# Attention scores: contracting the correction matmul over 64 rows instead of 128

## The chip, the cores and the metric

The kernel runs on one core of a Trainium2 chip. The metric is the device time of one execution in microseconds (us); lower is better. TensorE (PE in the profile) does the matmuls, with its weight loads shown as a row of their own (PEld); VectorE (DVE), ScalarE (ACT) and GpSimd (POOL) do the rest, and SyncE (SP) issues most transfers.

## The reference, cut to what matters

The program is a generative block for 512 tokens and 256 context tokens of width 1024: a first block (retention and mLSTM scans, then a SwiGLU layer) and a second one of four layers: latent attention (MLA), windowed attention (SWA), a long convolution (Hyena) and latent attention again. The change lies in the attention layers alone. There, for each head, and for each tile of 128 queries:

```
mla:  scores = (q_nope . k_nope + q_rope . k_rope) / sqrt(192)    # 128 + 64 features, 8 heads
swa:  scores = q . k / 8                                          # 64 features, 16 heads, grouped keys,
                                                                  # context keys and a window of 3 tiles
      p   = softmax(scores)                                       # swa: with a learned sink in the sum
      out = p @ v
```

The products are of float32 values. TensorE has a float type of shorter mantissa here (fp32r) that streams faster than plain float32, so the kernel splits most operands x into a high part (x rounded to fp32r) and a low part (x minus the high part) and sums the partial products.

## The kernel before, in words

A planner runs once and writes the whole program as a list of stages, `order`. Each engine's program goes through that list and emits its own part of every stage, with waits on semaphores that count finished stages. The order of TensorE's work is thus fixed in the list; no queue reorders it by hand.

For attention, the class `Attend` interleaves two units (a unit is a pair of 128-query score tiles, s = 0 and 1). `push` puts on the list: both `score` stages of the new unit, the pending `value` product (L1860), then the transposes of the previous unit's probabilities (`turn`, L1847), with its `value` products between them. VectorE takes the row maximum of each score tile (L2669), ScalarE the exponential (L2185), VectorE the normalisation (L2695); ScalarE copies the transposed probabilities out (L2193). In between, the planner places the projections (L1639 to L1641, the three partial products of `mm3`) of the next head. `warm` (L1650) streams throwaway products ahead of some stages.

`score` is the function that changes. A feature vector of 64 values would fill only half of the 128 rows over which a matmul contracts. So the queries are stacked: `u["q"]` in SWA and `u["qr"]` in MLA (the rotary part) hold the high part of the 64 features in rows 0 to 63 and the low part in rows 64 to 127. The keys (`k` in SWA, `KR` in MLA) hold the same 64 features twice, in rows 0 to 63 and again in rows 64 to 127: `k[0]` and `KR[0]` are the high parts, `k[1]` and `KR[1]` the low parts. One matmul of the stacked query with the high keys gives (high + low query) times high key. The matmul with the low keys gives (high + low query) times low key. It is the second one, at L1816 for MLA and at L1835 and L1837 for SWA, that the change touches. They are the last matmuls of each `score` call, and the call's semaphore increment hangs on the last of them.

MLA calls `score` with 768 keys (two parts, of 512 and 256 columns) or, for the context's queries in the first MLA layer, with 256 keys (one part). SWA calls it with the 256 context keys (L1828, L1835) and for four of six query tiles with a window of 256 or 384 keys as well (L1833, the mask by L1834, L1837).

The filter network of the Hyena layer (L1869, L1874) is the only place where a matmul uses fewer than 128 rows: its operands have 33 and 64 rows and 64 columns of weights. Those are plain float32.

Of the kernel before, what the change touches and what calls it, by code (L numbers as in the profile page):

```python
# [19 lines left out]
NC_, NX = 256, 512  # L20
# [93 lines left out]
def build_program(nc, I, O):  # L114
# [24 lines left out]
    def emptied(place):  # L139
        return place.prev.by.of(place.prev) if place.prev and place.prev.by else (pe.sem, 0)  # L140
# [114 lines left out]
    KR = (HH[:, 6, :], HL[:, 6, :])  # L255
# [119 lines left out]
    for l in range(4):  # L375
        for g, key in enumerate(("sh", "sc", "ga")):
            c0 = 24 * l + 8 * g
# [138 lines left out]
    qr, kr, pp, vbuf = Ring(2), Ring(2), Ring(5), Ring(2)  # L516
# [272 lines left out]
    for c in range(8):  # L789
        u = []  # L790
# [8 lines left out]
        if not c:  # L799
            branches()  # L800
            u = u[2:] + u[:2]
# [32 lines left out]
    for half in range(2):  # L834
        for jj in range(11):
            u = []
# [800 lines left out]
    def tensor_program(e, w):  # L1637
        def mm3(out, L, R, start, stop):
            e.matmul(out, L[0], R[0], start=start, stop=False)  # L1639
            e.matmul(out, L[0], R[1], start=False, stop=False)  # L1640
            return e.matmul(out, L[1], R[0], start=False, stop=stop)  # L1641

        def warm(place, *paced):

            w.wait_ge(*act.of("zeror"))
            w.wait_ge(*emptied(place))
            for mark, n in paced:
                wait_all(w, mark)
                for _ in range(n):
                    e.matmul(ps[:, place.i, :], zeror[:, :], onesr[:, 0:1].broadcast_to([P, 512]), start=True, stop=True)  # L1650
# [143 lines left out]
        def score(u, s, bk, sm):  # L1794
            l, h = u["l"], u["h"]
            w.wait_ge(*emptied(bk[0]))
            w.wait_ge(*emptied(bk[1]))
            base = bk[0].i * 512
            if u["kind"] == "mla":
                i = h % 2  # L1800
                q0 = u["qts"][s] * P
                w.wait_ge(*dve.of(("qr", l, h // 2)))
                w.wait_ge(*dve.of(("qn", l, h, NC_)))
                w.wait_ge(*dve.of(("kn", l, h, 0)))
                w.wait_ge(*dve.of(("kn", l, h, NC_)))
                w.wait_ge(*dve.of(("half", l, 6)))
                if q0 < NC_:
                    w.wait_ge(*dve.of(("qrc", l, h // 2)))
                    w.wait_ge(*dve.of(("qn", l, h, 0)))
                q = slice(q0, q0 + P)  # L1810
                parts = [(psf[:, base + c0:base + min(u["k1"], c0 + 512)], c0, min(u["k1"], c0 + 512)) for c0 in range(0, u["k1"], 512)]
                for o, c0, c1 in parts:
                    mm3(o, (QN[i][0][:, q], QN[i][1][:, q]), (KN[0][:, i, c0:c1], KN[1][:, i, c0:c1]), True, False)
                    e.matmul(o, u["qr"][:, q], KR[0][:, c0:c1], start=False, stop=False)
                for o, c0, c1 in parts:
                    x = e.matmul(o, u["qr"][:, q], KR[1][:, c0:c1], start=False, stop=True)  # L1816
            else:
                qt = u["qt"]
                if qt == 2 and s == 0:
                    warm(bk[0], (None, idle_before["tile", h == 0, h % 2]))  # L1820
                w.wait_ge(*dve.of(("q2", l, h)))
                w.wait_ge(*dve.of(("q2c", l, h)))
                w.wait_ge(*dve.of(("kg", l, u["grp"])))
                w.wait_ge(*dve.of(("kgc", l, u["grp"])))
                q = u["q"][:, s, qt * P:qt * P + P]
                k = u["k"]
                o = psf[:, base + 256:base + 512]
                e.matmul(o, q, k[0][:, 0:NC_], start=True, stop=False)  # L1828
                if qt >= 2:
                    w.wait_ge(*act.of("setup2"))  # L1830
                    c0, c1, m0 = u["cols"]
                    o2 = psf[:, base + 512:base + 512 + c1 - c0]
                    e.matmul(o2, q, k[0][:, c0:c1], start=True, stop=False)  # L1833
                    e.matmul(o2, identr[:, :], MSK2[:, m0:m0 + c1 - c0], start=False, stop=False)  # L1834
                x = e.matmul(o, q, k[1][:, 0:NC_], start=False, stop=True)  # L1835
                if qt >= 2:
                    x = e.matmul(o2, q, k[1][:, c0:c1], start=False, stop=True)  # L1837
            x.then_inc(*pe.up(("score", l, h, u["qt"], s), *(u["free"] if s else [])))

        def turn(u, c, n, b, p):  # L1840
# [81 lines left out]
        def inverse(m, o, f, seg, ib):  # L1922
# [5 lines left out]
            for c in range(2):  # L1928
# [9 lines left out]
        do = {"shift": shift, "zeros": zeros, "sum_squares": sum_squares, "product": product, "tokens": tokens, "r_score": r_score, "r_value": r_value,  # L1938
              "head_sq": head_sq, "ml_cols": ml_cols, "ml_max": ml_max, "m_score": m_score, "m_value": m_value, "m_den": m_den, "m_out": m_out,
              "out_sum": out_sum, "score": score, "turn": turn, "value": value, "net_in": net_in, "net_2": net_2, "filter": filter_,  # L1940
              "tab": tab, "z_turn": z_turn, "forward": forward, "inverse": inverse}
        for kind, args in order:
# [1350 lines left out]
```

## Time and profile before

| | |
|---|---|
| median of 3 runs | 3237.07 us |
| lowest, highest | 3235.46, 3245.92 us |
| profiled execution, its own time | 3235.46 us |
| its span, first to last instruction | 3233.7 us |
| mean granted TensorE clock | 0.970 |
| TensorE matmuls busy | 2957.5 us, 91% |

The span is what the trace covers; 1.8 us of the profiled execution's own time lie around it. Matmuls are pipelined: a matmul's row is longer than the distance to the next one's start, so the distances of starts tell what a matmul costs, and busy time tells it only roughly. A load (PEld) that starts while an earlier matmul streams costs nothing by itself.

### The profile page before, as it was taken

How to read it: one execution, taken by the hardware profiler on the slowest of the kernel's cores; microseconds unless marked ns; L12 is line 12 of the kernel's file. 1: busy time of each engine (PE TensorE's matmuls, PEld its weight loads, DVE VectorE, ACT ScalarE, POOL GpSimd, SP SyncE). 2: the span in 40 equal slices, each digit the busy share in tenths (PEclk: the TensorE clock that was granted, in tenths of full speed). 3: DMA queues.
4: the chain of work that ended last, by engine and by line, in shares of the span. 5: the costliest groups of instructions: out<-in, count | busy, mean ns of one | idle time of the engine just before them, and what ended most of it. 6: DMA issues, size and time to landing. Idle time of an engine off the chain costs nothing.

```text
span 3233.7 us, 36177 instructions
## 1 busy us (share of the span) xinstructions
PE 2957.5 (91%) x14524; PEld 2366.7 (73%) x14524; DVE 1836.2 (57%) x3248; ACT 1187.7 (37%) x2079; POOL 93.8 (3%) x176
## 2 busy tenths in 40 slices
PE   7999889999999999889998888999998877989997
PEld 5767658778887787777796777788875556867776
DVE  5446678877675555444635555474435667445444
ACT  4234242232222434434534444452322110454443
POOL 0000000100000100000100000011000000000000
PEclk9999989999999999999999999999998998999999
DMA  6222115645454321002220000233321210322002
GB/s 229 98 85 85 65 52 208 233 143 177 158 180 152 130 92 40 14 1 98 79 59 14 20 7 1 98 118 108 114 68 55 62 58 17 130 72 65 27 1 91
DMA packets 102880, 283.53 MB, mean 88 GB/s; under 512 B 16758, under 2 KB 34455, under 8 KB 102456
## 3 DMA queue, kind: packets, MB, share of 16 engines
q1 hardware_dynamic: 91448, 243.80, 22.7%
q0 software_dynamic: 9392, 32.48, 2.7%
q10 hardware_dynamic: 1872, 4.93, 0.4%
q8 instruction: 114, 1.87, 0.2%
q14 instruction: 54, 0.44, 0.0%
HBM read 257.05 MB, written 24.12 MB: 87 GB/s over the span
## 4 chain that ended last, share of the span: by engine, by line
PE 80%; DVE 10%; ACT 8%; issue 2%; ACTq 0%; DMA 0%; POOL 0%; SPq 0%; DVEq 0%; POOLq 0%
PE ps L1639 19%; PE ps L1641 19%; PE ps L1640 19%; PE ps L1860 4%; PE ps L1672 3%; PE ps L1918 2%; PE ps L1892 2%; ACT pt L2193 2%; PE ps L1847 2%; PE ps L1934 1%; ACT tmp L2185 1%; PE ps L1772 1%; PE ps L1881 1%; ACT tmp L2019 1%; DVE tmp L2533 1%
## 5 line engine op out<-in xcount | busy, mean ns | idle before, releaser
L1639 PE MATMUL ps<-hh,whi 128*128 128x256 f32 (+1 forms) x2424 | 915.5, 378 | 24.8 <-DVE hl L2369 14.4
L1641 PE MATMUL ps<-hh,wlo 128*128 128x256 f32 (+1 forms) x2424 | 871.5, 360 | 0.0
L1640 PE MATMUL ps<-hl,whi 128*128 128x256 f32 (+1 forms) x2424 | 871.2, 359 | 0.0
L1639 PEld LDWEIGHTS ps<-hh,whi 128*128 128x128 f32 x2424 | 459.7, 190 | 126.8 <-issue 23.5
L1640 PEld LDWEIGHTS ps<-hl,whi 128*128 128x128 f32 x2424 | 460.5, 190 | 91.2 <-issue 20.8
L1641 PEld LDWEIGHTS ps<-hh,wlo 128*128 128x128 f32 x2424 | 458.6, 189 | 71.4
L2378 DVE TENSOR_TENSOR wlo<-raw,whi 128x1024 fp32r<-128x1024 f32 x249 | 304.1, 1222 | 252.6 <-ACT whi L1996 252.2
L1996 ACT ACTIVATE whi<-raw 128x1024 fp32r<-128x1024 f32 x249 | 262.7, 1056 | 322.7 <-PE ps L1641 306.8
L1860 PE MATMUL ps<-pt,v 128*128 128x256 f32 x768 | 209.7, 395 | 17.9 <-ACT pt L2193 17.7
L2193 ACT ACTIVATE pt<-ps 128x512 f32<-128x512 f32 (+1 forms) x200 | 109.1, 578 | 275.5 <-PE ps L1847 274.9
L1860 PEld LDWEIGHTS ps<-pt,v 128*128 128x128 f32 x768 | 134.3, 193 | 46.0 <-ACT pt L2193 34.5
L2295 DVE CUSTOM_DVE_ANT_0 junk<-mb 128x1024 bf16<-128x1024 f32 x128 | 156.1, 1219 | 1.8 <-DMA mb<-in_wmod 1.4
L2669 DVE TENSOR_REDUCE sm<-ps 128x1 f32<-128x768 f32 (+3 forms) x176 | 125.0, 734 | 52.8 <-PE ps L1816 44.7
L2185 ACT ACTIVATE tmp<-ps,sm 128x768 f32<-128x768 f32 (+3 forms) x176 | 127.0, 726 | 29.0 <-DVE sm L2680 19.3
L2300 DVE CUSTOM_DVE_ANT_0 mb<-mb 128x1024 f32<-128x1024 f32 x96 | 117.6, 1225 | 3.3
L1847 PE MATMUL ps<-ident,tmp 128*128 128x128 f32 x768 | 113.5, 279 | 5.7 <-DVE tmp L2695 1.5
L1847 PEld LDWEIGHTS ps<-ident,tmp 128*128 128x128 f32 x768 | 92.9, 143 | 29.8 <-DVE tmp L2695 14.9
L1650 PE MATMUL ps<-onesr,zeror 128*128 128x512 f32 x344 | 92.9, 417 | 13.1 <-DVE hl L2369 7.5
L1672 PE MATMUL ps<-tmp,ones 128*128 128x512 f32 (+1 forms) x232 | 94.7, 534 | 9.6 <-ACT tmp L1970 9.5
L1639 PE MATMUL ps<-hh,xhi 128*128 128x512 f32 (+1 forms) x264 | 95.8, 363 | 5.2 <-DVE hl L2369 5.2
L2624 DVE TENSOR_TENSOR tmp<-tmp 128x512 f32<-128x512 f32 (+2 forms) x46 | 27.8, 603 | 122.4 <-ACT tmp L2219 122.4
L1639 PE MATMUL ps<-whi,hh 128*128 128x256 f32 x336 | 96.0, 286 | 0.0
(357 smaller groups left out, 4665.0 us busy)
## 6 DMA issues: line engine op xcount, KB each, us to landing
raw<-in_wall SPq DMA_DIRECT2D x261, 512.0 KB, 3.9
mb<-in_wmod SPq DMA_DIRECT2D x128, 512.0 KB, 3.6
xb<-xpark SPq DMA_DIRECT2D x24, 384.0 KB, 4.8
xpark<-F POOLq DMA_DIRECT2D x32, 256.0 KB, 2.3
upark<-tmp POOLq DMA_DIRECT2D x18, 384.0 KB, 2.7
u<-upark SPq DMA_DIRECT2D x24, 256.0 KB, 3.0
early<-in_wm SPq DMA_DIRECT2D x8, 512.0 KB, 5.6
early<-in_wmod POOLq DMA_DIRECT2D x8, 512.0 KB, 7.1
```

What stands on the lines that cost most here:

```text
L1639: e.matmul(out, L[0], R[0], start=start, stop=False)
L1640: e.matmul(out, L[0], R[1], start=False, stop=False)
L1641: return e.matmul(out, L[1], R[0], start=False, stop=stop)
L1672: x = e.matmul(ps[:, p.i, 0:c1 - c0], ones[:, :], TMP[:, t.i, c0:c1], start=k == 0, stop=k == nk - 1)
L1847: x = e.transpose(ps[:, b.i, o:o + P], TMP[:, u["t"][s].i, (2 * c + q) * P:(2 * c + q + 1) * P], ident[:, :])
L1860: x = e.matmul(ps[:, b.i, o:o + 256], u["v"][:, kt, :], PT[:, p.i, 256 * q:256 * q + 256], start=2 * c + q == 0, stop=2 * c + q == nk - 1)
L1996: A(WSLOT[i][0], raw[:, m % NR, :], ACT.Copy).then_inc(*whi.up(m))
L2185: x = A(TMP[:, t.i, 0:u["w"]], psf[:, c0:c0 + u["w"]], ACT.Exp, scale=u["scale"], bias=S_[:, 2 + s:3 + s], accum_out=S_[:, 4 + s:5 + s])
L2193: A(PT[:, p.i, 0:256 * n], ps[:, b.i, 0:256 * n], ACT.Copy).then_inc(*act.up(("pt", u["l"], u["h"], u["qt"], c), b))
L2295: x = e.tensor_tensor_reduce(junk[:, :], buf, cb[:, 0, :], 1.0, 0.0, ALU.mult, ALU.add, MODX[:, c:c + 1])
L2378: TT(lo, raw[:, m % NR, :], hi.bitcast(F32), ALU.subtract).then_inc(*wlo.up(m))
L2669: e.tensor_reduce(SM[:, sm.i, s:s + 1], psf[:, c0:c0 + u["w"]], AX.X, ALU.max).then_inc(*dve.up(("mx0", l, h, qt, s)))
```

## The change

The matmuls with the low part of the keys contract over rows 0 to 63 only. They then give high query times low key; the product of low query and low key is left out of the sum. Both operands are sliced to 64 partitions; the columns of weights (128), the streamed columns, the output and the accumulation stay as they are.

```diff
--- before.py
+++ after.py
@@ -1813,7 +1813,7 @@
                     mm3(o, (QN[i][0][:, q], QN[i][1][:, q]), (KN[0][:, i, c0:c1], KN[1][:, i, c0:c1]), True, False)
                     e.matmul(o, u["qr"][:, q], KR[0][:, c0:c1], start=False, stop=False)
                 for o, c0, c1 in parts:
-                    x = e.matmul(o, u["qr"][:, q], KR[1][:, c0:c1], start=False, stop=True)
+                    x = e.matmul(o, u["qr"][0:64, q], KR[1][0:64, c0:c1], start=False, stop=True)
             else:
                 qt = u["qt"]
                 if qt == 2 and s == 0:
@@ -1832,9 +1832,9 @@
                     o2 = psf[:, base + 512:base + 512 + c1 - c0]
                     e.matmul(o2, q, k[0][:, c0:c1], start=True, stop=False)
                     e.matmul(o2, identr[:, :], MSK2[:, m0:m0 + c1 - c0], start=False, stop=False)
-                x = e.matmul(o, q, k[1][:, 0:NC_], start=False, stop=True)
+                x = e.matmul(o, q[0:64, :], k[1][0:64, 0:NC_], start=False, stop=True)
                 if qt >= 2:
-                    x = e.matmul(o2, q, k[1][:, c0:c1], start=False, stop=True)
+                    x = e.matmul(o2, q[0:64, :], k[1][0:64, c0:c1], start=False, stop=True)
             x.then_inc(*pe.up(("score", l, h, u["qt"], s), *(u["free"] if s else [])))
 
         def turn(u, c, n, b, p):
```

## Rows read from the trace of the kernel before

**Rows 1.** The page, parts 1 and 4: busy time; shares of the chain that ended last.

```profile
PE 2957.5 (91%) x14524; PEld 2366.7 (73%) x14524; DVE 1836.2 (57%) x3248; ACT 1187.7 (37%) x2079; POOL 93.8 (3%) x176
...
PE 80%; DVE 10%; ACT 8%; issue 2%; ACTq 0%; DMA 0%; POOL 0%; SPq 0%; DVEq 0%; POOLq 0%
```

**Rows 2.** Busy time by stretch: us, busy us of each engine (count), granted clock, DMA share.

```profile
1240.00:1500.00 260.00, 229.09 (x1314) 195.42 (x1314) 119.73 (x230) 111.47 (x229) 0.00 (x0) 0.98 0.06 22
1700.00:2040.00 340.00, 291.42 (x1558) 240.46 (x1559) 187.62 (x494) 158.14 (x405) 0.00 (x0) 0.95 0.03 10
2960.00:3160.00 200.00, 180.46 (x1009) 153.18 (x1008) 92.27 (x150) 91.89 (x172) 0.00 (x0) 0.99 0.05 17
```

**Rows 3.** Matmuls by line and form: count, busy us, mean ns, idle before.

```profile
L1835 PE MATMUL ps<-kg,q 128*128 128x256 f32 x96 | 28.3, 295 | 0.0
L1816 PE MATMUL ps<-hl,qr 128*128 128x512 f32 x64 | 26.1, 407 | 0.0
...
L1816 PE MATMUL ps<-hl,qr 128*128 128x256 f32 x80 | 23.0, 287 | 0.0
...
L1837 PE MATMUL ps<-kg,q 128*128 128x384 f32 x32 | 12.6, 394 | 0.0
...
L1837 PE MATMUL ps<-kg,q 128*128 128x256 f32 x32 | 8.9, 279 | 0.0
```

**Rows 4.** Timeline of the first MLA layer, two changed matmuls: start us, us, engine.

```profile
1312.16 0.51 PE L1816 MATMUL ps<-hl,qr 128*128 128x512 f32 x2
1312.39 0.19 PEld L1639 LDWEIGHTS ps<-kn,hh 128*128 128x128 f32 x1
1312.51 0.40 PE L1639 MATMUL ps<-kn,hh 128*128 128x512 f32 x1
```

**Rows 5.** Matmuls by line and form, plain float ones of 512 columns.

```profile
L1791 PE MATMUL ps<-tmp,ones 128*128 128x512 f32 x8 | 4.2, 605 | 0.1
...
L1874 PE MATMUL ps<-tmp,fw 64*64 64x512 f32 x2 | 1.1, 614 | 0.0
```

**Rows 6.** Timeline around the filter network's second matmul, L1874.

```profile
2308.11 0.40 PE L1641 MATMUL ps<-hh,wlo 128*128 128x512 f32 x1
2308.44 0.19 PEld L1874 LDWEIGHTS ps<-tmp,fw 64*64 64x64 f32 x2 [0.36 <-issue]
...
2308.49 0.13 PEld L1874 LDWEIGHTS ps<-tmp,fw 64*64 64x64 f32 x1
...
2309.01 0.19 PEld L1639 LDWEIGHTS ps<-hh,whi 128*128 128x128 f32 x1 [0.38 <-issue]
...
2309.12 0.19 PEld L1640 LDWEIGHTS ps<-hl,whi 128*128 128x128 f32 x1
...
2309.23 0.28 PE L1640 MATMUL ps<-hl,whi 128*128 128x256 f32 x1
```

**Rows 7.** The chain that ended last, three of its pieces: start us, us, what.

```profile
1243.92 0.34 PE ps L1816 x2
...
2033.92 0.86 PE ps L1860 x4
...
3154.82 0.35 PE ps L1816 x2
```

**Rows 8.** Timeline in the SWA layer, between a score call and the transposes.

```profile
1859.18 0.28 PE L1837 MATMUL ps<-kg,q 128*128 128x256 f32 x1
1859.18 0.30 PEld L1860 LDWEIGHTS ps<-pt,v 128*128 128x128 f32 x2
1859.30 0.59 PE L1860 MATMUL ps<-pt,v 128*128 128x256 f32 x2
...
1860.22 0.20 PEld L1847 LDWEIGHTS ps<-ident,tmp 128*128 128x128 f32 x2 [0.32 <-DVE tmp L2695]
```

**Rows 9.** Busy time in two us of the SWA layer, columns as in rows 2.

```profile
1845.00:1847.00 2.00, 2.00 (x7) 2.00 (x8) 1.14 (x5) 0.69 (x3) 0.00 (x0) 0.50 0.00 0
```

## The prediction, made before the change was run

> **What bounds the kernel now.** I read the page first. The matmuls of TensorE are busy for 91% of the span and stand for 80% of the chain that ended last [rows 1], so the reader should see that TensorE sets the time and that work added to it shows, where the chain runs through it. Three stretches hold the attention layers in which the changed lines run: an MLA layer from 1240 us on, the SWA layer from 1700 us, a second MLA layer from 2960 us [rows 2]. In them TensorE is busy for 88%, 86% and 90% of the time, at a mean granted clock of 0.95 or more, thus mostly at 2.4 GHz.
>
> The forms of the changed lines say how many instructions are touched: L1816 runs 144 times (64 with 512 columns, 80 with 256), L1835 96 times, L1837 64 times, 304 in all [rows 3]. A call of `score` emits its changed matmuls as its last ones, one directly behind the other: two on L1816 where the keys are 768 columns wide (64 calls), one where they are 256 wide (16 calls), and L1835 with or without L1837 in the 96 calls of SWA. So there are 80 + 96 = 176 calls, each with one run of changed matmuls.
>
> The timeline shows why weight loads cost nothing today [rows 4]. Each load starts at the same moment as the matmul before its own: the load for L1639 starts at 1312.39, while the second of the two L1816 streams, and L1639 itself follows at 1312.51 without a seam. Two such changed matmuls, of 512 and 256 columns, take 0.35 us from the first's start (1312.16) to L1639's; one column thus costs 0.35 / 768 us, 512 of them 0.23 us and 256 of them 0.12 us. This is what the change puts at risk.
>
> **What the change removes.** It halves the rows (128 to 64) over which 304 matmuls contract, so the product of the low half of the queries with the low half of the keys falls out. The count of instructions, of columns streamed, of waits and of semaphore increments stays. Does a matmul of fewer rows stream faster? The only ones of fewer rows here are those of L1874 and L1869. L1874 with 64 rows and 512 columns takes 614 ns; the plain float matmul L1791 with 128 rows takes 605 ns [rows 5]. So fewer rows buy nothing in streaming, and I take 0 for the removed part. The loads of the changed matmuls get shorter at most, and they lie under other matmuls already. From this side there is nothing to win.
>
> **What the change adds.** It adds a change of the array's shape: 128 rows, then 64, then 128 again, once per call, 352 changes in all. No row of the trace has a 64*128 matmul; the nearest are the filter network's four (64*64 and 33*64), which stand alone between ordinary 128*128 matmuls [rows 6]. There:
> - Going in: the 512-column L1641 starts at 2308.11 and would stop streaming at 2308.34. The load for L1874 starts at 2308.44, not at 2308.11 where it would be prefetched. So the load waits until the array is done, 0.10 us past the stream, and then lies bare.
> - Coming out: the next load (L1639) again starts only once L1874 has left, at 2309.01, and L1640's load, which marks the true start of L1639's matmul, at 2309.12: 0.11 us of bare load.
> - Sum: without a seam the two records of L1874 would take 2 x 0.215 us (the spacing of L1860's records, 0.86 us for four [rows 7]) from 2308.34 on, and L1640 would start at 2308.34 + 0.43 + 0.12 = 2308.89. It starts at 2309.23: 0.34 us for in and out. The other three instances show the same seam.
> - L1874 loads 64 columns of weights, and its second load follows its first by 0.05 us; the changed matmuls load 128 columns, for which the rows on the way out show 0.11 us. So I add 0.06 us: **0.40 us per call**.
>
> That the gap comes from the shape and not from the number format I take from the SWA timeline: L1860 is a plain float matmul too, behind the split ones of L1837, and its load starts together with L1837 (1859.18), with no gap [rows 8]. Waits are no cause either: L1860 also has its waits, and they have passed by then. The bounds of the price are 0 (only a change of columns counts, and here the columns stay 128) and 0.40 us; 0.2 us is what is left if the array only has to empty and the loads stay prefetched. I take 0.40, since the matmuls with fewer array rows show all of it. Inside a run of two changed matmuls the second load can be prefetched, as the second of L1874's was.
>
> The Trainium skill ("TensorEngine Tiling (Array Packing)", Key Properties) says that changing the tiling mode, not merely the tile, drains TensorE, and counts 64x128 beside 128x128 as a mode. By that rule all 352 changes cost something, so the case of no change below falls away; the gaps at L1874 agree with it, and whether a change in rows alone does so no row here shows.
>
> **What of it is on the path.** I counted the runs of changed matmuls on the chain that ended last: 37 of 48 calls in the first MLA layer, 47 of 96 in SWA, 29 of 32 in the second MLA layer, 113 of 176 (the first starts at 1243.92, the last at 3154.82) [rows 7]. What follows them on the chain is TensorE again (another `score`, or L1860) in 110 cases, so going out is on the path as going in is; in 3 it is the maximum on VectorE (L2669), which saves 0.2 us each. A chain that gets longer makes the end later by all of it: 113 x 0.40 - 3 x 0.2 = 44.6 us.
>
> The other 63 calls lie beside work of the softmax. In SWA these are 49 calls. Around 1858 us TensorE has both score calls done and the two L1860 records, which start at 1859.30, have streamed by about 1859.73, and is then held by VectorE's L2695 until 1860.22, with 0.22 us of transposes between [rows 8]; of 0.5 us some 0.2 to 0.3 us is real slack, against 0.80 us for two calls. So the cover is too small, and I take half of the price: 49 x 0.20 = 10 us. For the 14 of MLA I take 0.15 us: 2 us. What gets late there is L1847, then ScalarE's copy L2193 and the next L1860.
>
> Sum: 44.6 + 10 + 2 = 56.6 us, on the profiled execution's own 3235.46 us, which is 1.6 us below the median of the runs shown: 3292 us. Nothing off the path at all gives 3280 us, everything on it (176 x 0.40 = 70.4) gives 3306 us. DMA issues, other queues and buffers keep their order; they are only delayed.
>
> **The rivals.**
> - Only the emptying costs, about 0.2 us per call, since loads are still prefetched across the change: 113 x 0.2 + 3 = 26 us, 3261 us. For it: none of rows 6 has a change of rows alone. Against it: in both directions there the load, too, starts late.
> - No change in time: keeping 128 columns is no change of shape to the array. Then all is as before, 3235 to 3240 us. For it: only 64-column rows show the gap. Against it: the gap has the same size at 33 and at 64 rows.
> - The other side, faster: 64 rows stream or sum up sooner, so each changed matmul costs half its spacing. The run on a path call is 0.35 us in MLA and some 0.23 us in SWA, by the cost of a column above; half of it in 66 and 47 calls gives 11.6 + 5.4 = 17 us, 3218 us. It decides from the point where the saving per call exceeds the seam. Against it: L1874's 614 ns.
> - A dearer seam: the clock. In SWA it is already below full (0.95), with places at half of it (0.50, the 1.2 GHz level, around 1846 us [rows 9]). If the added idle time of the array brings more of the layer to that level, SWA grows by another 10 to 30 us: 3305 to 3325 us.
>
> **How the numbers follow.** Main case 0.64 (own range 3278 to 3308), only the emptying 0.13, no change 0.12, faster 0.04, dearer 0.07. The likeliest gives 3292 us. The range 3250 to 3318 takes in the main case, the smaller seam and most of the dearer one, and leaves out no change and faster. A measurement of this kernel can tell about 0.3% (10 us) from no change; so slower has 0.64 + 0.13 + 0.07 = 0.84, same 0.12, faster 0.04.
>
> **What would show it.** In the trace after, the rows of L1816, L1835 and L1837 carry the form 64*128. The load of the first of each run starts about 0.1 us after the end of the stream before it instead of at the start of the previous matmul, and the load behind the run does so too. From L1814 to the first matmul behind the run, the distance grows by about 0.40 us. The three stretches grow by about 16, 29 and 12 us, the rest by nothing. Equal loads and equal spacing would prove me wrong at the price; the seams without the growth would prove me wrong about the cover.

## The result and the profile after

The change makes the kernel slower: 3295.96 us median (3278.24 to 3307.38, 22 runs) against 3240.62 us (3235.46 to 3245.92, 4 runs), a ratio of 1.0171, 95% interval 1.0145 to 1.0197. That is 55 us. Forecast were 56.6 us on the profiled execution, 3292 us in place of 3235.46; the one profiled after the change took 3295.2 us, 59.7 more. The engines run the same instructions in the same order; the seams between some matmuls and the granted clock differ. A seam is what goes by between two matmuls beyond the streaming of their columns.

From the page of the changed kernel, part 1 (busy time) and part 4 (shares of the chain), to be read against [rows 1]:

```profile
PE 3028.2 (92%) x14524; PEld 2386.0 (72%) x14524; DVE 1838.2 (56%) x3248; ACT 1188.4 (36%) x2079; POOL 93.7 (3%) x176
...
PE 82%; DVE 9%; ACT 7%; issue 1%; ACTq 0%; DMA 0%; POOL 0%; SPq 0%; DVEq 0%; POOLq 0%
```

TensorE's matmul rows grow by 71 us and its loads by 19, no other engine's rows by more than 2. To see where, I cut the trace at the first and the last start of a score matmul in each attention layer. First the kernel before, then the changed one (stretch, us, busy us of PE, PEld, DVE, ACT, POOL, granted clock, DMA share, GB/s):

```profile
1243.10:1481.30 238.20, 208.65 (x1204) 178.64 (x1203) 105.72 (x205) 99.96 (x209) 0.00 (x0) 0.98 0.03 10
1707.30:2033.40 326.10, 280.44 (x1521) 231.96 (x1519) 181.35 (x476) 155.26 (x397) 0.00 (x0) 0.95 0.03 9
2970.80:3154.50 183.70, 166.09 (x935) 141.50 (x934) 83.42 (x137) 81.70 (x154) 0.00 (x0) 0.99 0.04 12
```

```profile
1246.00:1502.70 256.70, 228.85 (x1204) 184.93 (x1203) 106.47 (x205) 100.07 (x209) 0.00 (x0) 0.95 0.03 10
1726.90:2080.30 353.40, 316.32 (x1522) 242.11 (x1520) 182.14 (x477) 155.66 (x397) 0.00 (x0) 0.92 0.03 8
3018.20:3213.90 195.70, 178.94 (x935) 144.24 (x934) 83.86 (x137) 81.78 (x154) 0.00 (x0) 0.98 0.04 11
```

The three stretches grow by 18.5, 27.3 and 12.0 us, 57.8 us together; forecast were about 16, 29 and 12. Between them nothing grows (226.0 and 937.4 us before, 224.2 and 937.9 after). The first stretch starts 2.9 us later, but in the attention kernels below, whose instructions ahead of it are the same, it starts anywhere between 1242.9 and 1247.9 us. Note the last-but-two column too: the granted clock falls in all three. The trace's record of the clock has its two levels, 2.4 and 1.2 GHz: the three stretches spent 10.2, 30.7 and 3.4 us at 1.2 GHz before (44.4 together) and 23.9, 54.6 and 6.8 us after (85.3).

Why each call costs shows in the timeline of the SWA layer after the change. It answers to [rows 4], where loads lie under the running matmul:

```profile
1884.78 0.34 PE L1834 MATMUL ps<-msk,identr 128*128 128x384 f32 x1
1885.04 0.18 PEld L1835 LDWEIGHTS ps<-kg,q 64*128 64x128 f32 x1 [0.25 <-issue]
1885.05 0.38 PE L1835 MATMUL ps<-kg,q 64*128 64x256 f32 x1
1885.15 0.19 PEld L1837 LDWEIGHTS ps<-kg,q 64*128 64x128 f32 x1
1885.27 0.34 PE L1837 MATMUL ps<-kg,q 64*128 64x384 f32 x1
1885.53 0.19 PEld L1828 LDWEIGHTS ps<-kg,q 128*128 128x128 f32 x1 [0.20 <-issue]
1885.54 0.39 PE L1828 MATMUL ps<-kg,q 128*128 128x256 f32 x1
1885.64 0.19 PEld L1833 LDWEIGHTS ps<-kg,q 128*128 128x128 f32 x1
1885.76 0.34 PE L1833 MATMUL ps<-kg,q 128*128 128x384 f32 x1
```

L1834's 384 columns have streamed by 1884.78 + 0.175 = 1884.95. The load of L1835 could have begun at 1884.78, under L1834; it begins at 1885.04, 0.09 us after the stream's end, and is bare for 0.11 us, until the next load can start (1885.15). Inside the run L1837's load is prefetched again. On the way out the same: L1837 has streamed by 1885.44, L1828's load begins at 1885.53 and the next one at 1885.64. From L1834's start to L1833's (1885.76) are 0.98 us, for 384 + 256 + 384 + 256 = 1280 columns, which take 0.58 us at [rows 4]'s 0.35 us for 768. The seam, in and out, is 0.40 us. It is no single case: in the 153 calls that ran at 2.4 GHz in both traces, the distance from the matmul ahead of the changed run to the second one behind it grew by 0.39 us in the median, and by almost nothing in 12 of them, where a wait had stood before.

The forms by line, against [rows 3]:

```profile
L1835 PE MATMUL ps<-kg,q 64*128 64x256 f32 x96 | 38.6, 402 | 0.0
L1816 PE MATMUL ps<-hl,qr 64*128 64x512 f32 x64 | 33.3, 520 | 0.0
...
L1816 PE MATMUL ps<-hl,qr 64*128 64x256 f32 x80 | 24.3, 304 | 0.0
...
L1837 PE MATMUL ps<-kg,q 64*128 64x384 f32 x32 | 12.6, 394 | 0.0
...
L1837 PE MATMUL ps<-kg,q 64*128 64x256 f32 x32 | 8.9, 277 | 0.0
```

L1835, always the first of its run, goes from 295 to 402 ns: the bare load is in its row. L1837, never the first, stays at 394 and at 279 against 277 ns. So 64 rows stream no faster than 128.

### The profile page after: what moved, and what is told of

It reads as the page before. It is cut to its first block, busy times and chain, and to the rows that moved or that the text cites. A ratio compares the mean times of both kernels' runs of the same rounds, so it can differ in the third digit from the quotient of the medians.

```text
span 3293.4 us, 36177 instructions
## 1 busy us (share of the span) xinstructions
PE 3028.2 (92%) x14524; PEld 2386.0 (72%) x14524; DVE 1838.2 (56%) x3248; ACT 1188.4 (36%) x2079; POOL 93.7 (3%) x176
## 4 chain that ended last, share of the span: by engine, by line
PE 82%; DVE 9%; ACT 7%; issue 1%; ACTq 0%; DMA 0%; POOL 0%; SPq 0%; DVEq 0%; POOLq 0%
PE ps L1639 19%; PE ps L1641 19%; PE ps L1640 19%; PE ps L1860 6%; PE ps L1672 3%; PE ps L1847 2%; PE ps L1918 2%; PE ps L1892 2%; PE ps L1934 1%; ACT pt L2193 1%; PE ps L1816 1%; PE ps L1772 1%; PE ps L1881 1%; ACT tmp L2019 1%; PE ps L1835 1%
## 5 line engine op out<-in xcount | busy, mean ns | idle before, releaser
L1641 PE MATMUL ps<-hh,wlo 128*128 128x256 f32 (+1 forms) x2424 | 871.2, 359 | 0.0
L1640 PE MATMUL ps<-hl,whi 128*128 128x256 f32 (+1 forms) x2424 | 870.6, 359 | 0.0
L1640 PEld LDWEIGHTS ps<-hl,whi 128*128 128x128 f32 x2424 | 460.1, 190 | 90.9 <-issue 20.8
L1641 PEld LDWEIGHTS ps<-hh,wlo 128*128 128x128 f32 x2424 | 458.3, 189 | 71.2
L1860 PE MATMUL ps<-pt,v 128*128 128x256 f32 x768 | 225.2, 417 | 15.9 <-ACT pt L2193 15.8
L1847 PE MATMUL ps<-ident,tmp 128*128 128x128 f32 x768 | 116.3, 288 | 1.5 <-DVE tmp L2695 1.5
L1847 PEld LDWEIGHTS ps<-ident,tmp 128*128 128x128 f32 x768 | 99.0, 149 | 20.4 <-DVE tmp L2695 5.1
```

The costliest lines, as they stand in the source:

```text
L1847: x = e.transpose(ps[:, b.i, o:o + P], TMP[:, u["t"][s].i, (2 * c + q) * P:(2 * c + q + 1) * P], ident[:, :])
L1860: x = e.matmul(ps[:, b.i, o:o + 256], u["v"][:, kt, :], PT[:, p.i, 256 * q:256 * q + 256], start=2 * c + q == 0, stop=2 * c + q == nk - 1)
```

## The experiments

Each ratio is to the kernel before, timed beside it. Three theories were to be told apart: the cost comes from the change of the array's shape (a price per seam), or from each matmul with fewer rows (a price per matmul), or partly from the clock.

**The two halves alone.** Only the diff's lines in `score` for SWA, or only those for MLA.

> Only the SWA layer's two low-key matmuls (L1835, L1837) contract over 64 rows; MLA is as before. Seam theory (0.40 us per call on the path, half of that beside the softmax): 96 calls cost about 28 us, ratio to before 1.009. If the price hung on something that comes once per kernel, or on the clock, the two halves of the change would not add up to its 55 us.

> Only the MLA layers' low-key matmul (L1816) contracts over 64 rows; SWA is as before. Seam theory: 80 calls cost about 28 us, ratio 1.009, with 16 us in the first MLA layer and 12 us in the second.

Measured: SWA alone 1.0083 (1.0066 to 1.0101), MLA alone 1.0095 (1.0066 to 1.0123). They add up to 1.018, the whole change is at 1.0171. SWA costs 27.2 us in its stretch, as in the whole change, with the same 54.6 us at 1.2 GHz, while the MLA layers of that kernel stay at 10.2 and 3.4 us there, as before. The MLA kernel's two layers grow by 18.7 and 16.2 us, where 16 and 12 were expected. Its second MLA layer has the very instructions of the changed kernel, but took 199.9 us, not 195.7:

```profile
2993.40:3193.30 199.90, 183.12 (x935) 147.18 (x934) 83.83 (x137) 81.80 (x154) 0.00 (x0) 0.96 0.04 11
```

Its clock is 0.96 against 0.98. TensorE spent 17.1 us of this stretch at the 1.2 GHz level, and 6.8 us in the changed kernel. So 10.3 us more at the lower level cost 4.2 us: **0.41 us for each us there**. It is measured in this layer alone; what I work out with it for the other layers is an estimate.

**Is it every matmul of fewer rows?** 96 rows, then 32 rows, then the other half of the array.

```diff
-                x = e.matmul(o, q, k[1][:, 0:NC_], start=False, stop=True)
+                x = e.matmul(o, q[0:96, :], k[1][0:96, 0:NC_], start=False, stop=True)
...
+                x = e.matmul(o, q[0:32, :], k[1][0:32, 0:NC_], start=False, stop=True)
...
+                x = e.matmul(o, q[64:128, :], k[1][64:128, 0:NC_], start=False, stop=True)
```

> All three low-key matmuls contract over 96 rows (half of the low-by-low product is left out). If the cost comes from the array being set to a half-height shape, 96 rows still need the full shape and the time is that of before (ratio 1.000, no seam at L1816 and L1835). If any operand of fewer than 128 rows costs a seam, the ratio is 1.017 as with 64 rows.

> The low-key matmuls contract over rows 0 to 31 (half of high query by low key is left out as well). If the price is that of changing the array's shape, 32 rows cost what 64 do: ratio 1.017, form 32*128, the same seam of 0.39 us. If fewer rows made the emptying or the load shorter, the ratio would be lower, 1.010 to 1.014.

> The low-key matmuls contract over rows 64 to 127 instead of 0 to 63 (high query by low key is left out, low by low is kept). If the cost is that of changing the array's shape, the half does not matter: ratio 1.017, the same seam of 0.40 us. If loads into the other half could go ahead under a running matmul, the way in or out would lose its bare 0.11 us load: ratio 1.012.

Measured: 96 rows 1.0007 (0.9996 to 1.0017), 32 rows 1.0188 (1.0172 to 1.0204), rows 64 to 127 1.0177 (1.0153 to 1.0200). With 96 rows there is no seam; L1835 and L1837 take what they took at 128 rows:

```profile
L1835 PE MATMUL ps<-kg,q 96*128 96x256 f32 x96 | 28.7, 299 | 0.0
...
L1837 PE MATMUL ps<-kg,q 96*128 96x256 f32 x32 | 9.0, 282 | 0.0
```

With 32 rows the first MLA and the SWA stretch take 256.7 and 353.3 us, those of the changed kernel to 0.1 us. So what costs is that the operand fits into half of the array or less, not how few rows it has nor which half it is in. The Trainium skill ("TensorEngine Tiling (Array Packing)", Tiling Modes) lists modes of 128, 64 and 32 rows; that 96 rows run as 128 do fits this list. The Trainium skill ("TensorE: Matmul & The Clock Gate", Why this matters for your kernels) says that a single matmul of 32 rows takes the time of one of 128: true here for its streaming (L1837 with 256 columns takes 276 ns with 32 rows, 279 with 128), and by that alone the change would have cost nothing.

**More seams with the same matmuls, and fewer.** In the split kernels each low-key matmul follows its own part's high-key ones, in MLA (below) and likewise in SWA; in the merged kernels the low-key matmuls of both calls of a unit stand together behind the second (`low` in the diff emits those of one call). Each has a twin with 128 rows for the order alone.

```diff
                     e.matmul(o, u["qr"][:, q], KR[0][:, c0:c1], start=False, stop=False)
-                for o, c0, c1 in parts:
-                    x = e.matmul(o, u["qr"][:, q], KR[1][:, c0:c1], start=False, stop=True)
+                    x = e.matmul(o, u["qr"][0:64, q], KR[1][0:64, c0:c1], start=False, stop=True)
```

```diff
-            x.then_inc(*pe.up(("score", l, h, u["qt"], s), *(u["free"] if s else [])))
+            if s == 0:
+                pending.append(low)
+            else:
+                pending.pop()().then_inc(*pe.up(("score", l, h, u["qt"], 0)))
+                low().then_inc(*pe.up(("score", l, h, u["qt"], 1), *u["free"]))
```

> 64 rows as in the change, but each low-key matmul stands right behind its own part's high-key ones, so that the 64 MLA calls with 768 keys and the 64 SWA calls with a window have two runs of 64-row matmuls instead of one: 176 + 128 = 304 seam pairs. Seam theory: 0.31 us effective per pair (55 / 176) gives 55 + 40 = 95 us over before, ratio 1.029. If the cost went with the number of 64-row matmuls (304 in both) the time would be that of the change, ratio 1.017.

> The order of the split kernel with 128 rows everywhere: the control for the order alone. Seam theory: no seam, ratio 1.000. If the order itself costs (another bank between the parts), it shows here.

> 64 rows, but the low-key matmuls of both score calls of a unit stand together behind the second call: 88 seam pairs instead of 176. Seam theory: half of the change's 55 us, about 28 us over before, ratio 1.0085, plus what the later end of the first call costs (next control). If the cost went with the 304 matmuls, 1.017.

> The order of the merged kernel with 128 rows: the control. The first score call of a unit ends about 0.7 to 1.2 us later, and with it VectorE's first maximum; where the chain goes through that maximum it costs, which I expect at 0 to 5 us, ratio 1.000 to 1.002.

Measured: split 1.0396 (1.0370 to 1.0422), its twin 0.9995 (0.9982 to 1.0008); merged 1.0126 (1.0107 to 1.0144), its twin 1.0034 (1.0021 to 1.0048). A price per matmul is ruled out: 304 matmuls of 64 rows in all three, and 30, 55 and 130 us. The merged pair differs by 0.0092 or 30 us for 88 seams, as expected; its order costs 11 us by itself, more than the 5 I had allowed. In the MLA layers the two merged kernels spent the same time at 1.2 GHz (10.2 us in each layer), and there the 64 rows cost 8.4 and 5.5 us for 24 and 16 seams: 0.35 us each with no part of the clock in it. In SWA they cost 19.6 us for 48 seams, with 24 us more at 1.2 GHz. The split kernel cost 130 us, where I expected 95. The stretches say why:

```profile
1246.40:1531.70 285.30, 259.02 (x1205) 195.20 (x1203) 106.81 (x205) 100.34 (x209) 0.00 (x0) 0.88 0.03 9
...
3073.30:3292.90 219.60, 204.43 (x937) 152.60 (x935) 84.26 (x137) 81.97 (x154) 0.00 (x0) 0.91 0.03 10
```

The clock falls to 0.88 and 0.91 in the MLA layers (68 and 38 us at 1.2 GHz, against 10 and 3 before). The first grows by 47.1 us; by the 0.41 above, 58 us more at the lower level account for about 24 of them, and 80 seams for the other 23, 0.29 us each. By this estimate seams cost once as time and once more through the clock.

**The same array time without a seam.** All matmuls have 128 rows, and each score call streams throwaway columns instead.

```diff
+                for n in (256, 256, 256):
+                    e.matmul(psf[:, base + 256:base + 256 + n], zeror[:, :], onesr[:, 0:1].broadcast_to([P, n]), start=False, stop=False)
                 for o, c0, c1 in parts:
                     x = e.matmul(o, u["qr"][:, q], KR[1][:, c0:c1], start=False, stop=True)
```

> No matmul of 64 rows. In place of the seam each of the 176 score calls streams three throwaway 128-row matmuls of 256 columns (zero weights, added to the scores' bank) ahead of its low-key run: 3 x 0.117 = 0.35 us of array time per call, against the 0.39 us of the seam, but as streaming instead of idling. In the change the array's time at the half clock grew as well (MLA 1 from 10 to 24 us, SWA from 38 to 58 us). If the clock bears part of the change's 55 us, as I now think (about 15 us), this kernel costs about 0.35/0.39 x 40 = 36 us and its time at half clock is that of before; MLA 1 grows by 12, SWA by 17, the second MLA by 10 us. If the clock plays no part and the loss is all array time, it costs 0.35/0.39 x 55 = 50 us with SWA growing by 24 us.

Measured: 1.0104 (1.0089 to 1.0119), 34 us. The three throwaway matmuls take 0.34 us (1878.61 to 1878.95), and the clock does not fall:

```profile
1878.61 0.50 PE L1838 MATMUL ps<-onesr,zeror 128*128 128x256 f32 x3
1878.95 0.28 PE L1839 MATMUL ps<-kg,q 128*128 128x256 f32 x1
```

```profile
1246.60:1495.30 248.70, 221.07 (x1346) 193.17 (x1345) 106.35 (x205) 99.98 (x209) 0.00 (x0) 0.99 0.03 10
1720.70:2059.70 339.00, 299.41 (x1807) 261.30 (x1807) 181.66 (x477) 154.86 (x397) 0.00 (x0) 0.96 0.03 9
2998.40:3191.60 193.20, 176.62 (x1028) 152.05 (x1027) 84.22 (x137) 81.69 (x154) 0.00 (x0) 0.99 0.04 12
```

The stretches grow by 10.5, 12.9 and 9.5 us, 32.9 together, where 12, 17 and 10 were expected, and have 10 us less at 1.2 GHz than before (34.1 against 44.4), worth 4.2 us. The expectation's 38 and 58 us at the lower clock in SWA are 31 and 55: the record of the clock has to be counted from the first row's start, which comes 10.4 us into it. So 37 us of delay come from 176 x 0.34 = 60 us of added array time: 62% gets through. At 0.40 us per call this would be 0.62 x 70.4 = 44 us. The changed kernel's 57.8 us with 41 us more at 1.2 GHz (85.3 against 44.4), worth 16.8 us, leave 41.0 us. The two lie 3 us apart. The clock's part is an estimate from the rate above, not isolated by a run of its own.

**The price in a dense stretch.** In the projections, one throwaway matmul in the middle of 253 products, with 64 or with 128 rows.

```diff
+                if k == 4 and a == g.groups[0][0]:
+                    e.matmul(ps[:, p.i, 0:256], zeror[0:64, :], onesr[0:64, 0:1].broadcast_to([64, 256]), start=False, stop=False)
                 x = mm3(ps[:, p.i, 0:b - a], L, R, k == 0, k == g.nk - 1)
```

> Attention as before. In the projections, where TensorE streams densely, 253 of the products get one throwaway matmul of 64 rows and 256 columns (zero weights) in their middle: 253 seam pairs with nothing of another engine to hide them. Against its twin with 128 rows: 253 x 0.40 = 101 us more (ratio 1.031 between the two) if the price of 0.40 us per pair holds; 253 x 0.20 = 51 us if only the emptying were paid.

> The twin: the same 253 throwaway matmuls with 128 rows. They cost their streaming alone, 253 x 0.12 = 30 us over before, ratio 1.009.

Measured: 1.0378 (1.0357 to 1.0399) against 1.0057 (1.0035 to 1.0078). The difference of 0.032 is 104 us, 0.41 us per seam, at nearly the same clock (0.972 and 0.973, 190 and 177 us at 1.2 GHz in the whole span). By the 0.41 above those 13 us are worth 5, which leaves 0.39 us per seam. The twin itself costs 18 us, less than the 30 expected, but it has 19 us less at 1.2 GHz than the kernel before (196), worth 8 us by the same rate; 26 us are close to 253 times the 0.11 us that a throwaway matmul takes below. The timelines, with 64 rows and then with 128:

```profile
1556.39 0.40 PE L1641 MATMUL ps<-hh,wlo 128*128 128x512 f32 x1
1556.72 0.18 PEld L1699 LDWEIGHTS ps<-onesr,zeror 64*128 64x128 f32 x1 [0.36 <-DVE hl L2621]
...
1557.02 0.19 PEld L1639 LDWEIGHTS ps<-hh,whi 128*128 128x128 f32 x1
...
1557.24 0.28 PE L1640 MATMUL ps<-hl,whi 128*128 128x256 f32 x1
```

```profile
1504.82 0.39 PE L1641 MATMUL ps<-hh,wlo 128*128 128x512 f32 x1
1504.82 0.19 PEld L1699 LDWEIGHTS ps<-onesr,zeror 128*128 128x128 f32 x1
1505.05 0.27 PE L1699 MATMUL ps<-onesr,zeror 128*128 128x256 f32 x1
...
1505.16 0.28 PE L1639 MATMUL ps<-hh,whi 128*128 128x256 f32 x1
...
1505.28 0.28 PE L1640 MATMUL ps<-hl,whi 128*128 128x256 f32 x1
```

From L1641 to L1640 it takes 0.85 us with 64 rows, 0.46 us with 128: 0.39 us. The row names VectorE's L2621 as the releaser of the load, yet the twin, with the same work on VectorE, has its load at 1504.82 together with L1641: a releaser that is inferred can be one that merely came last.

None of the variants beats the kernel before; the 128-row split order (0.9995) equals it.

## Why the prediction held, and where two of its terms did not

- **Nothing to win from fewer rows: right.** L1837 streams at 277 against 279 ns, and 96 rows at 1.0007.
- **A seam of 0.40 us per call: right.** 0.40 us in the SWA timeline, 0.39 in the median call and in the dense timeline, 0.41 from the times. It came from four isolated matmuls of 64 columns, enlarged by 0.06 us for the longer load. The shape of the seam (0.09 us empty, 0.11 us of load, each way) is the forecast one. The rival of only the emptying, 0.2 us, falls with it, as does that of no change, since keeping 128 columns did not help. The rule of the Trainium skill ("TensorEngine Tiling (Array Packing)", Key Properties) that a change of mode drains TensorE agrees with these traces for a change in rows alone, which no row of before could show.
- **113 of 176 calls on the chain, 64%: borne out.** In the pad kernel 62% of the added array time came through; by layer, with the clock's part taken out as above, 73%, 48% and 87%, against 77%, 49% and 91% of the calls on the chain. The count of a line's pieces on the chain was a good estimate of what share of a delay counts.
- **12 us from the calls off the chain: wrong.** The step said that their cover was too small and took half of the price in SWA. The waits it was to fill were in fact enough. In SWA the loads of L1847 waited for VectorE's L2695 like this, before and then after (us in total, times, longest):

```profile
PEld ps L1847 <- DVE tmp L2695: 12.1, 36, 0.5
```

```profile
PEld ps L1847 <- DVE tmp L2695: 2.3, 9, 0.3
```

  Nearly 10 us of waiting were eaten, and 44.6 us for the calls on the chain alone is already more than the array time came to (41.0 us). I had judged the cover from one unit, with the delay of both its calls in front of it.
- **No clock term in the sum: wrong.** I kept the clock for a rival, as 10 to 30 us on top with a chance of 0.07. It happened, with 41 us more at the 1.2 GHz level in the three stretches, worth about 17 us, 10 of them in SWA.

So the total (56.6 us against 55 from the times and 59.7 from the two profiled executions) is close by luck in part: an off-path term of 12 us that was not there, and a clock term of about 17 us that was left out, nearly cancel. Even by stretch they hide each other: SWA's 27.3 us are some 17 of array time and 10 of clock, where I had 19 on the path and 10 off it.

## What to carry to other kernels

A matmul that uses half of the array's rows or less, set between full ones, saves no streaming and costs about 0.4 us for going in and out (0.39 to 0.41 us here): each way the next load starts only 0.09 us after the stream's end and then lies bare for 0.11 us. Rows that do harmless work, as the doubled keys did here, are cheaper; where small shapes are needed, put them in one run (88 seams cost 30 us over their twin, 176 cost 55, 304 cost 130). To estimate what a delay costs, take the share of the delayed calls that lie on the chain, leave the others at nothing while waits of the same size stand behind them, and then ask whether the added idle time can drop the clock.

## What the runs showed of the hardware that was not expected

- The idle time of the seams lowers the granted clock: the three stretches spent 44 us at 1.2 GHz before, 85 us with 176 seams and 160 us with 304, while nearly the same time spent on throwaway streaming left them at 34 us. Each us at the lower level cost 0.41 us in the second MLA layer, not a full half; no run shows why.
- The second MLA layer met the lower clock for 6.8 us in the changed kernel's profile, for 17.1 us with the same instructions in the MLA-only kernel, and for 27.3 us with 32 rows (204.1 us in place of 195.7), so a single profile of a kernel with seams can be 8 us off in one layer.
